# Split fp32r products for the last block's input, branch and output projections

**Profiler page.** One profiled execution on the slowest core, in us unless ns is written; L12 is line 12 of the kernel. 1 busy time (PEld: TensorE's weight loads), 2 busy tenths in 40 slices (PEclk: granted clock), 3 DMA queues, 4 the chain that ended last, 5 costly groups with the idle time before them and its releaser, 6 DMA issues.

```text
span 2837.6 us, 37841 instructions
## 1 busy us (share of the span) xinstructions
PE 2581.8 (91%) x15622; PEld 2140.8 (75%) x15622; DVE 1607.3 (57%) x3085; ACT 960.0 (34%) x1542; POOL 814.3 (29%) x668
## 2 busy tenths in 40 slices
PE   8999999999999999999999999998979776777777
PEld 7998998989999989989989978876864222332232
DVE  5557994436565557965346553344166656566552
ACT  4444644514444335553234321622013111221121
POOL 0015770000000018740000000000056666666663
PEclk9999999999999999999999999998989877788888
DMA  6565772034545556751145544431489999999996
GB/s 212 190 173 111 191 177 82 1 123 162 181 148 179 185 127 167 164 145 60 33 133 181 192 120 134 139 114 50 147 295 349 368 374 367 358 371 371 369 371 245
DMA packets 324731, 557.35 MB, mean 196 GB/s; under 512 B 16200, under 2 KB 245586, under 8 KB 324562
## 3 DMA queue, kind: packets, MB, share of 16 engines
q1 hardware_dynamic: 250834, 286.48, 34.0%
q0 software_dynamic: 73728, 268.47, 24.8%
HBM read 553.85 MB, written 1.05 MB: 196 GB/s over the span
## 4 chain that ended last, share of the span: by engine, by line
PE 81%; DVE 9%; issue 7%; ACT 2%; DMA 1%; SPq 0%; POOL 0%; another core or an unknown queue 0%; DVEq 0%
PE bank L2381 17%; PE bank L334 15%; PE bank L403 8%; PE bank L404 8%; PE bank L405 8%; PE banks_to L403 3%; PE banks_to L404 3%; PE banks_to L405 3%; DVE banks_to L963 3%; PE banks_to L1142 2%; PE banks_to L334 2%; DVE gdn_conv L1048 2%; PE bank L1142 2%; PE bank L660 1%; PE bank L614 1%
## 5 line engine op out<-in xcount | busy, mean ns | idle before, releaser
L403 PE MATMUL bank<-operand_hi,weights_high 128*128 128x256 f32 x2432 | 686.8, 282 | 3.6 <-DVE operand_lo L760 2.1
L404 PE MATMUL bank<-operand_lo,weights_high 128*128 128x256 f32 x2432 | 682.1, 280 | 0.0
L405 PE MATMUL bank<-operand_hi,weights_low 128*128 128x256 f32 x2432 | 681.9, 280 | 0.0
L403 PEld LDWEIGHTS bank<-operand_hi,weights_high 128*128 128x128 f32 x2432 | 458.5, 189 | 7.1 <-issue 3.5
L404 PEld LDWEIGHTS bank<-operand_lo,weights_high 128*128 128x128 f32 x2432 | 459.9, 189 | 0.2
L405 PEld LDWEIGHTS bank<-operand_hi,weights_low 128*128 128x128 f32 x2432 | 458.7, 189 | 0.0
L381 POOL TENSOR_TENSOR weights_low<-weights,weights_high 128x1024 fp32r<-128x1024 f32 x128 | 309.5, 2460 | 476.9 <-ACT weights_high L344 476.9
L344 ACT CAST weights_high<-weights 128x1024 fp32r<-128x1024 f32 x392 | 386.0, 1043 | 74.7 <-DMA weights<-in_ffn_w_in 74.7
L395 DVE TENSOR_TENSOR weights_low<-weights,weights_high 128x1024 fp32r<-128x1024 f32 x264 | 308.1, 1220 | 92.4 <-ACT weights_high L344 92.3
L2381 PE MATMUL bank<-proj,residual 128*128 128x512 f32 x484 | 256.4, 669 | 96.8 <-issue 96.7
L2381 PE MATMUL bank<-weights,residual 128*128 128x512 f32 x480 | 242.4, 652 | 59.3 <-issue 59.0
(11 more groups left out here) (419 smaller groups left out, 3820.9 us busy)
## 6 DMA issues: line engine op xcount, KB each, us to landing
weights<-in_ffn_w_in SPq DMA_DIRECT2D x88, 1024.0 KB, 5.1
weights<-in_mix_w_in SPq DMA_DIRECT2D x64, 1024.0 KB, 11.4
weights<-in_ffn_w_out SPq DMA_DIRECT2D x44, 1024.0 KB, 4.9
weights<-in_w_in SPq DMA_DIRECT2D x24, 1024.0 KB, 5.4
weights<-in_cnv_w_o SPq DMA_DIRECT2D x8, 1024.0 KB, 6.8
weights<-in_gdn_w_o SPq DMA_DIRECT2D x8, 1024.0 KB, 5.2
weights<-in_mix_w_out SPq DMA_DIRECT2D x8, 1024.0 KB, 5.2
weights<-in_peer_w_q SPq DMA_DIRECT2D x8, 1024.0 KB, 5.4
```

The costliest lines, as they stand in the source:

```text
L403: t.matmul(out, w_hi, x_hi, start=start, stop=False, skip_group_check=skip)
L404: t.matmul(out, w_hi, x_lo, start=False, stop=False, skip_group_check=skip)
L405: return t.matmul(out, w_lo, x_hi, start=False, stop=stop, skip_group_check=skip)
```

**Timings so far.**

| what | value |
|---|---|
| time before, median of 3 | 2841.51 us (2840.92 to 2841.97) |
| time of the profiled execution | 2839.23 us |
| span of the profile | 2837.6 us |
| mean granted TensorE clock | 0.939 of full speed |
| TensorE busy | 2581.8 us, 91% |
| VectorE, ScalarE, GpSimd busy | 57%, 34%, 29% |
| ScalarE rounding of half a block (128 x 1024) | 1043 ns mean, 392 times |
| VectorE low part of a pair of gated tiles (128 x 512) | 0.70 us in the chain |
| load of a 1 MB block of the last block's input weights | 5.4 us median from issue to landing |
| granted clock in 1718 to 1870 us and in 1958 to 2039 us | 1.00 and 1.00 |

**Task.**

```python
def second_block(x, ...):
    for l in range(DEPTH_2):                       # DEPTH_2 = 1
        h = rms_norm(x, norm1_g[l])
        proj = jnp.einsum("bsd,de->bse", h, w_in[l])
        xm, o_pre, gate_pre, xl, lru_gate, merge_pre = jnp.split(proj, split_points, axis=-1)
        gate_pre = gate_pre + b_gates[l].astype(gate_pre.dtype)
        y_m = mlstm_branch(xm, o_pre, gate_pre, ...)
        y_l = lru_branch(xl, lru_gate, ...)
        g_m, g_l = jnp.split(jax.nn.sigmoid(merge_pre), 2, axis=-1)
        merged = (g_m * jnp.einsum("bsc,cd->bsd", y_m, w_branch_mlstm[l])
                  + g_l * jnp.einsum("bsc,cd->bsd", y_l, w_branch_lru[l]))
        x = x + jnp.einsum("bsd,de->bse", merged, w_out[l])
        h2 = rms_norm(x, norm2_g[l])
        x = x + peer(h2, peer_w_q[l], peer_sub_keys[l], peer_u[l], peer_v[l])
    return rms_norm(x, final_norm_g)
```

**Change tried.** The input, branch and output projections of the last block become three fp32r products each. Their weights are rounded by ScalarE and the low parts subtracted by GpSimd; the normalized input, the mLSTM output, the LRU output and the merged sum are each split by ScalarE and VectorE. For the 24 input blocks the ring has four slots, and the other two hold rounded weights. The matmuls for the mLSTM gates read the unsplit normalized input and stay fp32. Other lines of the diff put slot_of(b) where b % SLOTS stood.

```diff
--- before.py
+++ after.py
@@ -155,6 +155,26 @@
 RING = Ring()
 
+DENSE, DENSE_END = RING.first["xl", 2], RING.first["mlstm", 2]
+
+
+def slot_of(b):
+    if b < DENSE:
+        return b % SLOTS
+    if b < DENSE_END:
+        return (DENSE + (b - DENSE) % 4) % SLOTS
+    return (DENSE + (0, 1, 4, 2, 5, 3)[(b - DENSE_END) % SLOTS]) % SLOTS
+
+
+def freed_by(b):
+
+    if DENSE + 4 <= b < DENSE_END:
+        return b - 4
+    if DENSE_END <= b < DENSE_END + SLOTS:
+        return DENSE_END - (4, 3, 3, 2, 2, 1)[b - DENSE_END]
+    return b - SLOTS
+
+
 def columns(w, layer, col):
     return w[layer:layer + 1, :, col:col + 256].rearrange("o (k p) c -> p (o k) c", p=P)
 
@@ -217,17 +237,28 @@
...
+        self.x = sb("residual", [P, KT, NT])
+        y_at = self.next_address()
+        self.y = sb("branch", [P, KT, NT])
...
         self.high = [at(f"weights_high{s}", KT, proj_at + (8 + s * KT) * tile) for s in range(HIGHS)]
+        conv_at = self.next_address()
         self.conv = sb("gdn_conv", [P, 24, NT])
...
+
+        self.split_mlstm = Pair(at("mlstm_out_hi", KT, proj_at + self.XM * tile), self.split_x.hi)
+        self.split_lru = Pair(at("lru_out_hi", KT, proj_at + self.LRU_X * tile), at("lru_out_lo", KT, proj_at + self.LRU_F * tile))
+        self.split_sum = Pair(self.split_x.lo, at("merged_lo", KT, y_at))
+        ring = [at(f"weights_high_in_ring{i}", KT, self.ring_at + (DENSE + 4 + i) % SLOTS * KT * tile) for i in range(2)]
+        self.high_early = [self.split_lru.lo, self.split_lru.hi]
+        self.high_dense = [ring + [self.high[0]], ring + [self.high[1]]]
+        self.high_last = [self.high[1], self.high[2], at("weights_high_in_conv", KT, conv_at)]
         self.silu = sb("ffn_silu", [P, 2, NT])
...
@@ -315,17 +346,17 @@
 
 def sync_load(X, m, S, b, src, dst=None):
-    s = b % SLOTS
+    s = slot_of(b)
     if b >= SLOTS:
-        X.sp.wait_ge(*S.used.at(b - SLOTS))
+        X.sp.wait_ge(*S.used.at(freed_by(b)))
     S.loaded[s].by(X.sync.dma_start(m.raw[s][:, :, :] if dst is None else dst, src), b)
 
...
@@ -357,6 +388,8 @@
         scalar_split(X, m, S, ("ffn1", 1), i - len(FFN_ORDER))
     elif stage[0] == "ffn1":
         scalar_mix_round(X, m, S, stage[1], i - len(FFN_ORDER))
+    elif stage == ("ffn2", LAYERS - 1):
+        scalar_dense_round(X, m, S, i - len(FFN_ORDER))
 
 MIX_BLOCKS = 32
...
@@ -1676,7 +1709,7 @@
             for k in range(KT):
                 w.wait_ge(*ready[k // 2])
                 ins = t.matmul(m.bank[4 + d][0:4, i * NT:(i + 1) * NT], m.block_ab[:, k, 8 * d + 4 * i:8 * d + 4 * i + 4],
-                               m.operand[:, k, :], start=(k == 0), stop=(k == KT - 1))
+                               m.y[:, k, :], start=(k == 0), stop=(k == KT - 1))
         S.gates_pe.by(ins, "logits", d)
         X.free[4 + d] = [S.gates_dve.at("c", d)]
 
...
@@ -1967,15 +2000,22 @@
             w.wait_ge(*(S.used.at(first + n) if h == 3 else S.mlstm_pe.at(name, h)))
             A.by(a.copy(conv[:, at + 2 * h:at + 2 * h + 2, :], m.two(b0 + h)), name, h)
     scalar_mlstm_weigh(X, m, S, *TURNS[0])
-    for this, ahead in zip(TURNS, [*TURNS[1:], None]):
+    for n, (this, ahead) in enumerate(zip(TURNS, [*TURNS[1:], None])):
         if ahead:
             scalar_mlstm_weigh(X, m, S, *ahead)
         scalar_mlstm_gather(X, m, S, *this)
+        if n in (1, 3, 5):
+            scalar_last_round(X, m, S, n // 2)
+        if n in (2, 4):
+            for i in (n - 2, n - 1):
+                scalar_high(X, S, "lru_out", i, m.split_lru.hi, proj[:, m.LRU_F:m.LRU_F + 8, :], S.lru_dve.at("y"))
     A.by(a.activation(proj[:, m.O:m.O + 8, :], proj[:, m.O:m.O + 8, :], ACT.Sigmoid), "o_gate")
     w.wait_ge(*S.mlstm_dve.at("h", 3, 1))
     A.by(a.square(m.y[:, :, :], m.operand[:, :, :]), "squared")
     w.wait_ge(*S.mlstm_dve.at("norms", "inverse"))
     A.by(a.activation(m.norm16[0:4, :], m.norm16[0:4, :], ACT.Sqrt), "root")
+    for h in range(4):
+        scalar_high(X, S, "mlstm_out", h, m.split_mlstm.hi, m.operand, S.mlstm_dve.at("y", h))
 
 def vector_mlstm_weigh(X, m, S, h, d):
@@ -2018,10 +2058,13 @@
 def vector_mlstm(X, m, S):
     v, w, V, H = X.vector, X.dve, S.mlstm_dve, m.operand
     vector_mlstm_weigh(X, m, S, *TURNS[0])
-    for this, ahead in zip(TURNS, [*TURNS[1:], None]):
+    for n, (this, ahead) in enumerate(zip(TURNS, [*TURNS[1:], None])):
         if ahead:
             vector_mlstm_weigh(X, m, S, *ahead)
         vector_mlstm_gather(X, m, S, *this)
+        if n in (3, 5):
+            for i in (n - 3, n - 2):
+                vector_rest(X, S, "lru_out", i, m.split_lru, m.proj[:, m.LRU_F:m.LRU_F + 8, :])
     vector_head_sums(X, m, V, ("norms",), S.mlstm_pe.at("norms"), m.norm16[0:4, :], 0, RMS_EPS, scale=1.0 / NT)
     for h in range(4):
         w.wait_ge(*S.mlstm_pe.at("norm_row", h))
@@ -2032,6 +2075,85 @@
         w.wait_ge(*V.at("normed", h))
         w.wait_ge(*S.mlstm_act.at("o_gate"))
         V.by(v.tensor_tensor(H[:, pairs_of(h), :], H[:, pairs_of(h), :], m.proj[:, m.O + 2 * h:m.O + 2 * h + 2, :], ALU.mult), "y", h)
+        if h:
+            vector_rest(X, S, "mlstm_out", h - 1, m.split_mlstm, H)
+    vector_rest(X, S, "mlstm_out", 3, m.split_mlstm, H)
+
+
+def dense_high(m, i):
+
+    return m.high_early[i] if i < 2 else m.high_dense[i >= 12][i % 3]
+
+
+def scalar_dense_round(X, m, S, i):
+    b = DENSE + i
+    if i == 14:
+        X.act.wait_ge(*S.tap.at("lru", 3, KT - 1))
+    scalar_round(X, m, S, b, dense_high(m, i), None if i < 2 else DENSE - 1 if i < 5 else b - 3)
+
+
+LAST_BLOCKS = 12
+
+
+def last_block(j):
+    return RING.first["branch_m", 2] + j
+
+
+def scalar_last_round(X, m, S, j):
+
+    b = last_block(j)
+    if j == 1:
+        X.act.wait_ge(*S.lru_dve.at("y"))
+    scalar_round(X, m, S, b, m.high_last[j % 3], (DENSE_END - 1, None, DENSE_END + 2)[j] if j < 3 else b - 3)
+
+
+def pool_rest(X, m, S, b, high):
+    for q in range(2):
+        X.pool.wait_ge(*S.high.at(b, q))
+        S.rest.by(X.gpsimd.tensor_tensor(halves(m.low[slot_of(b)])[q], halves(m.raw[slot_of(b)])[q],
+                                         halves(high)[q].bitcast(F32), ALU.subtract), b, q)
+
+
+def pool_block_two(X, m, S):
+    for i in range(AHEAD, DENSE_END - DENSE):
+        pool_rest(X, m, S, DENSE + i, dense_high(m, i))
+    for j in range(LAST_BLOCKS):
+        pool_rest(X, m, S, last_block(j), m.high_last[j % 3])
+
+
+def tensor_dense_blocks(X, m, S, name, n):
+    for b in range(RING.first[name, 2], RING.first[name, 2] + n):
+        tensor_split_block(X, m, S, b, dense_high(m, b - DENSE), S.rest, m.split_x, split_at(S, "norm1") if b == DENSE else ())
+        X.free[b % BANKS] = [S.out_act.at(b)]
+        yield
+
+
+def tensor_last_blocks(X, m, S, name, x, ready):
+    for b in range(RING.first[name, 2], RING.first[name, 2] + 4):
+        tensor_split_block(X, m, S, b, m.high_last[(b - last_block(0)) % 3], S.rest, x, ready if b == RING.first[name, 2] else ())
+        X.free[b % BANKS] = [S.out_dve.at(b)]
+
+
+def scalar_dense_blocks(X, m, S, name, n, tile0):
+    first = RING.first[name, 2]
+    for i in range(n):
+        if first + i + AHEAD < DENSE_END:
+            scalar_dense_round(X, m, S, first + i + AHEAD - DENSE)
+        scalar_take_block(X, m, S, first + i, m.proj[:, tile0 + 2 * i:tile0 + 2 * i + 2, :])
+        yield
+
+
+def scalar_high(X, S, n, i, high, src, ready):
+    X.act.wait_ge(*ready)
+    S.x_high.by(X.scalar.copy(high[:, pairs_of(i), :], src[:, pairs_of(i), :]), n, i)
+
+
+def vector_rest(X, S, n, i, pair, src):
+    X.dve.wait_ge(*S.x_high.at(n, i))
+    S.x_low.by(X.vector.tensor_tensor(pair.lo[:, pairs_of(i), :], src[:, pairs_of(i), :],
+                                      pair.hi[:, pairs_of(i), :].bitcast(F32), ALU.subtract), n, i)
 
@@ -2052,35 +2174,42 @@
 
 def tensor_block_two(X, m, S):
-    x = m.operand
     tensor_mlstm_gates(X, m, S)
-    finish(tensor_blocks(X, m, S, ("xl", 2), 4, x, S.out_act, normed_at(S, "norm1")))
+    finish(tensor_dense_blocks(X, m, S, "xl", 4))
     tensor_gates_by_token(X, m, S)
     side = tensor_lru(X, m, S)
     for name, n in (("lru_gate", 4), ("xm", 8), ("merge", 8)):
-        for _ in tensor_blocks(X, m, S, (name, 2), n, x, S.out_act):
+        for _ in tensor_dense_blocks(X, m, S, name, n):
             next(side, None)
     finish(side)
     tensor_mlstm(X, m, S)
-    finish(tensor_blocks(X, m, S, ("branch_m", 2), 4, m.operand, S.out_dve, [S.mlstm_dve.at("y", h) for h in range(4)]))
-    finish(tensor_blocks(X, m, S, ("branch_l", 2), 4, m.proj[:, m.LRU_F:m.LRU_F + 8, :], S.out_dve, [S.lru_dve.at("y")] * 4))
-    finish(tensor_blocks(X, m, S, ("w_out", 2), 4, m.y, S.out_dve, [S.branch.at(2, b) for b in range(4)]))
+    tensor_last_blocks(X, m, S, "branch_m", m.split_mlstm, split_at(S, "mlstm_out"))
+    tensor_last_blocks(X, m, S, "branch_l", m.split_lru, split_at(S, "lru_out"))
+    tensor_last_blocks(X, m, S, "w_out", m.split_sum, split_at(S, "merged_sum"))
 
```

(61 more changed lines are left out.)

**Forecast.** TensorE was taken to set the pace: 45 us from shorter products (30 in the input blocks, 15 in the last twelve), less 9, 3 and 5, gives 28 us and 2813 us, between 2802 and 2825.

**After the run.** Slower: a run takes 0.52% more time than it did.

The changed kernel takes 2855.24 us (median of 8, 2852.74 to 2859.07), the kernel before 2840.78 us beside it (median of 8): a ratio of 1.0052, 95% interval 1.0042 to 1.0063. It is 0.5% slower; 2813 us was forecast.

The account below looks back on a forecast made before the run.

Parts of the forecast that it names:

- The step that failed: Split blocks: a TensorE block of 48 products takes 5.65 us, so GpSimd's 4.80 us subtraction per block hides under it.
- the sum: Whole kernel: 45 us of shorter products less 9, 3 and 5 us of costs, a gain of 28 us.
- The gain in the twelve last blocks: Branch and output blocks, 80.56 us without a gap: each 1.26 us shorter, 15 us in all before splitting costs.
- splitting the mLSTM output and the merged sum: Before the first branch block 3.5 us, for the merged sum 1 to 1.5; 5 us in the total.
- ScalarE's stall: Input blocks: roundings wait behind LRU copies, 1 to 2 us in the first direction, about 8 in the second, 9 together.
- the 24 blocks: Input blocks: each becomes 1.26 us shorter through split products, 30 us in all before stalls.
- The mLSTM's price: mLSTM stage: four VectorE subtractions of 0.70 us stand in a serial chain and cost 3 us.
- The rival named as strongest: 36 blocks: ScalarE's order ties roundings behind copies, 7.5 us per block plus stalls, 2880 us; 0.03 for slower overall.

**Why the prediction was wrong.**

The main cause: while GpSimd subtracts (two SBUF inputs), VectorE's instructions that read two SBUF inputs, and its tensor_scalars, can be held for about the length of a subtraction (one step of the gates takes up to 2.8 us instead of 0.7), and the VectorE chain of gates, convolution and LRU sets when TensorE can go on. Seven polynomial steps of that chain took 13.33 us instead of 4.96, and 24 convolution taps 18.06 instead of 9.54. With the subtraction replaced by memsets of nearly the same length, everything else kept, the kernel took 2809.63 us in place of 2855.24: the blocking is worth about 46 us, 41 of them in the input blocks (213.6 against 172.5 us from the first gate matmul to the first mLSTM matmul) and 7 in the mLSTM (100.5 against 93.6), where three VectorE additions in the chain take 2.4 us instead of 0.7; 2.5 us go the other way outside these stretches. In the kernel before, the same subtractions on an idle tile, which no block waits for, cost 33 us, and memsets of like length cost nothing (ratio 1.000, 0.999 to 1.0009).

The Trainium skill has the rule for two inputs, in "SBUF — State Buffer", section "Who interferes with whom": a VectorE instruction with two SBUF inputs contends with a GpSimd instruction that reads SBUF, not with one that only writes it. The trace agrees: of two VectorE instructions on 128x512 under the same pair of subtractions in the changed kernel, the one with an input in PSUM took 0.69 us and the one with both inputs in SBUF 2.44, and under memsets the latter took 0.69.

Point by point:

- The step that failed: "GpSimd's subtraction for one block, 4.80 us, hides under" TensorE's 5.65. What it does to VectorE was not asked, and the sum has that at nothing; it measured 46 us. The part of the mixer from which the 4.80 us were read has VectorE instructions that take one input from PSUM, so it showed no harm. The same trace held the warning some 55 us earlier, where the mixer's gates run the same polynomial on SBUF. VectorE's and GpSimd's timelines of the kernel before:

```profile
1074.29 13.65 DVE L873 SCALAR_TENSOR_TENSOR head_rows<-head_rows 8x256 f32<-8x256 f32 x7
```

```profile
1066.57 15.09 POOL L381 TENSOR_TENSOR weights_low<-weights,weights_high 128x1024 fp32r<-128x1024 f32 x6 [17.29 <-ACT weights_high L344]
```

  Seven steps on 256 elements take 13.65 us there, and seven on 512 elements take 4.96 in the last block before the change, when GpSimd was idle.

- The gain in the twelve last blocks came out at 10.0 us (81.3 to 71.3), and 10 net were forecast there: 15 for shorter products less 5 for splitting the mLSTM output and the merged sum. That the net is met is in part luck. TensorE's busy time fell by 11.1 us (81.28 to 70.15) and not by 15, beside a granted clock of 0.97 instead of 1.00, and in this stretch TensorE was idle for 1.2 us and not 5; the first products of the first branch block lie ahead of it in both kernels, and so does most of the split of the mLSTM output.
- ScalarE's stall was somewhat too high. 9 us were forecast for roundings that wait behind the LRU's steps. With memsets of like length, the input stretch is 22.6 us shorter than before (195.1 to 172.5) where 30 were forecast for the 24 blocks, so some 8 us are missing. Only 5.0 of them are idle time of TensorE (5.8 us against 0.8), 4.1 of it waiting for low parts; the rest is that its busy time fell by 27.6 us.
- The mLSTM's price was about right without the blocking: with memsets it takes 5.2 us more (88.4 to 93.6) to the end of its gated output. 3 us were forecast for the stage, and part of the 3.5 for splitting its output lies in this stretch too. With the blocking it was 12.1.
- The rival named as strongest, that ScalarE's order keeps the roundings from running ahead of the products (2880 us), did not come true: with the same order on ScalarE and one memset in place of each subtraction the kernel took 2806.9 us. The slower outcome came by a way that the prediction doesn't name.
- Without the blocking the sum holds in total: 2807 and 2810 us were measured with memsets (which leave the weights' low parts out), and 2813 was forecast in a range of 2802 to 2825.

**What to carry to other kernels.**

Before work is moved to GpSimd, look at what VectorE does in the same stretch: count its instructions with two SBUF inputs and its tensor_scalars, above all those in a serial chain, and price each with the GpSimd instruction that it may wait out. On VectorE the harm shows in no wait, only as a longer duration of an unchanged instruction, so compare the mean time of a VectorE line in stretches with GpSimd idle and busy. A VectorE input in PSUM, or GpSimd work that only writes, took the harm away here, but for the tensor_scalars under memsets.

**What was not expected of the hardware.**

- The blocking also holds for tensor_tensor_scan: four scans of 256 took 6.55 us under subtractions, 2.44 without.
- Either side can be the one that is held: with the subtractions beside the input blocks of the kernel before, one GpSimd subtraction that started during VectorE's 24 taps took 8.34 us instead of 2.4, and the taps kept their 9.54.
- A tensor_scalar with one SBUF input took 2.51 us instead of 0.41 under the subtractions, while a reciprocal with one kept its 3.34.
- A memset by GpSimd holds up a tensor_scalar on SBUF, 1.21 us against 0.41, and leaves scalar_tensor_tensor alone (4.96 us for seven, with and without).
- The mLSTM stretch lost time of its own: in the kernel before with the subtractions beside the input blocks, GpSimd idle in the mLSTM, its mean granted clock, between the levels of 1.2 and 2.4 GHz, was 0.78 of full speed where it was 0.86 before, and the products and steps from the query products on took 87.7 us against 81.3. That the clock is the reason was not tested.
